# Down-weight sums of the first FFN in every second unit, and an earlier split of a chunk's down block in the second

### Which function is being tuned?

```python
f = swiglu(rmsnorm(h, ffn1_pre_g), ffn1_w_gate, ffn1_w_up, ffn1_w_down)   # first FFN
h = h + 0.5 * rmsnorm(f, ffn1_post_g)
...                                                                    # token mixing, cross-attention
f = swiglu(rmsnorm(h, ffn2_pre_g), ffn2_w_gate, ffn2_w_up, ffn2_w_down)   # second FFN
h = rmsnorm(h + 0.5 * rmsnorm(f, ffn2_post_g), final_norm_g)

def swiglu(x, w_gate, w_up, w_down):
    return (silu(x @ w_gate) * (x @ w_up)) @ w_down
# x: 1024 x 1024, w_gate and w_up: 1024 x 2816, w_down: 2816 x 1024, all float32
```

### What was edited?

In the first FFN the down blocks were loaded and summed in units 1 to 11, one in each. They are now handled in units 1, 2, 4, 6, ..., 20. The load of a down block is issued right behind the load of weights of the unit in which it is summed, and its stores follow the next unit's load. In the second FFN ScalarE splits the down block 0 behind the gate of chunk 0 and no longer ahead of it, and the gate and up block of chunk 2 behind the high part of hidden chunk 0. VectorE splits down block j between `own_hid` and `own_hid_lo` of chunk j, and both halves of the gate and up block of chunk j+2 behind `own_hid_lo`; before, the first of these halves stood ahead of `own_hid_lo`, and down block j+1 behind it.

```diff
--- before.py
+++ after.py
@@ -190,6 +190,9 @@
             products += [(u, 2), (u, 6), (u, 5), (u, 7)] + [(u + 1, 1)] * (u + 1 < UNITS) + [(u, 4), (u, 3)]
         NUMBER = {p: q for q, p in enumerate(products)}
 
+        SUMMED_AT = [1, 2] + list(range(4, UNITS - 1, 2))
+        assert len(SUMMED_AT) == CHUNKS
+
         def left_slot(q):
 
             return (q + LEFTS // 2 - len(products)) % LEFTS
@@ -514,10 +517,10 @@
                 unit_load(u)
                 if u % 2 == 0 and u > 2:
                     lefts_store(u // 2 - 2)
-                if u - 2 < CHUNKS:
-                    rights_store(u - 2)
-                if u - 1 < CHUNKS:
-                    raw_load(u - 1)
+                if u - 1 in SUMMED_AT:
+                    rights_store(SUMMED_AT.index(u - 1))
+                if u in SUMMED_AT:
+                    raw_load(SUMMED_AT.index(u))
 
             def load_resid(m):
                 t = TILES[m]
@@ -677,9 +680,9 @@
                         for s in range(4):
                             hid_sum(u // 2 - 1, s)
                     block_sum(u, m)
-                if u <= CHUNKS:
+                if u in SUMMED_AT:
                     for s in range(4):
-                        down_sum(u - 1, s)
+                        down_sum(SUMMED_AT.index(u), s)
             for s in range(4):
                 hid_sum(CHUNKS - 1, s)
 
@@ -1127,7 +1130,7 @@
             half_hi(own_norm, 2 * NORM3 + 1)
             own_square_h(NORM3, 1)
             load_gains(own_norm, "ffn2_post_g", "final_norm_g")
-            for n in range(N_GU[1], N_DOWN[0] + 1):
+            for n in range(N_GU[1], N_DOWN[0]):
                 next_hi(n)
             act.wait_ge(own_norm["rstd_h"], NORM3 + 1)
             rstd_n = rstd[:, H_COL + 2 * NORM3:H_COL + 2 * NORM3 + 1]
@@ -1140,14 +1143,14 @@
                     act.wait_ge(ffn2["hid"], j - 1)
                 act.activation(own_gate[:, j % 2, :], bank(2 + j % 2)[:, 0:COLS], ACT.Silu, scale=rstd_n)\
                    .then_inc(ffn2["gate"], 1)
-                for n in range(ahead + 3 * j, min(ahead + 3 * j + 2, len(stream))):
+                for n in range(ahead + 3 * j, min(ahead + 3 * j + 2, len(stream))) if j else (N_DOWN[0],):
                     next_hi(n)
                 act.wait_ge(ffn2["turned"], j + 1)
                 if j >= 2:
 
                     act.wait_ge(ring_used, used(N_DOWN[j - 2]))
                 act.activation(own_hid_hi[:, j % 2, :], bank(4 + j % 2)[:, 0:COLS], ACT.Copy).then_inc(ffn2["hid_hi"], 1)
-                for n in range(ahead + 3 * j + 2, min(ahead + 3 * j + 3, len(stream))):
+                for n in range(ahead + 3 * j + 2 * (j > 0), min(ahead + 3 * j + 3, len(stream))):
                     next_hi(n)
             own_square_y(NORM4, 0, ffn2["half"], 1)
             own_square_y(NORM4, 1, ring_used, used(len(stream) - 1))
@@ -1566,7 +1569,6 @@
             rstd_n = rstd[:, H_COL + 2 * NORM3:H_COL + 2 * NORM3 + 1]
 
 
-            ahead = N_DOWN[0] + 1
             next_lo(N_GU[1] + 1)
             for j in range(CHUNKS):
                 dve.wait_ge(ffn2["gate"], j + 1)
@@ -1574,13 +1576,12 @@
                     dve.wait_ge(ffn2["turned"], j - 1)
                 dve.scalar_tensor_tensor(own_hid[:, j % 2, :], bank(2 + j % 2)[:, COLS:2 * COLS], rstd_n,
                                          own_gate[:, j % 2, :], ALU.mult, ALU.mult).then_inc(ffn2["hid"], 1)
-                block_ahead = range(ahead + 3 * j, min(ahead + 3 * j + 3, len(stream)))
-                for n in block_ahead[:1] if j else (N_DOWN[0],):
-                    next_lo(n)
+                if j < CHUNKS - 1:
+                    next_lo(N_DOWN[j])
                 dve.wait_ge(ffn2["hid_hi"], j + 1)
                 dve.tensor_tensor(own_hid_lo[:, j % 2, :], bank(4 + j % 2)[:, 0:COLS],
                                   own_hid_hi[:, j % 2, :].bitcast(F32), ALU.subtract).then_inc(ffn2["hid_full"], 1)
-                for n in block_ahead[1:] if j else block_ahead:
+                for n in (N_GU[j + 2], N_GU[j + 2] + 1) if j + 2 < CHUNKS else (N_DOWN[-1],) if j == CHUNKS - 2 else ():
                     next_lo(n)
             for cb in range(2):
                 own_scaled(NORM4, cb, 0.5)
```

### What does the profiler show before the change?

One profiled execution on the slowest core, in us unless ns is written; L12 is line 12 of the kernel. 1 busy time (PEld: TensorE's weight loads), 2 busy tenths in 40 slices (PEclk: granted clock), 3 DMA queues, 4 the chain that ended last, 5 costly groups with the idle time before them and its releaser, 6 DMA issues.

```text
span 1014.5 us, 12129 instructions; the slowest of 8 cores (1009.9 to 1014.5 us)
## 1 busy us (share of the span) xinstructions
PE 981.2 (97%) x4696; PEld 812.9 (80%) x4696; DVE 610.0 (60%) x559; ACT 477.0 (47%) x623; POOL 331.1 (33%) x284
## 2 busy tenths in 40 slices
PE   3999999999999999999999999999999999999996
PEld 2988788878888888878888888888877788877885
DVE  5895555655555455447463516776374478569885
ACT  6742332333333333344454315653463476468773
POOL 3787687687736426403000000542000002010000
PEclk9999999999999999999999999999999999999998
DMA  8236677676633233276995527432562189999940
GB/s 259 74 116 237 250 280 251 237 277 219 224 138 114 85 113 114 84 237 230 299 307 193 204 83 249 138 132 94 166 208 83 56 290 294 328 344 326 329 148 21
DMA packets 55017, 198.71 MB, mean 196 GB/s; under 512 B 5424, under 2 KB 5936, under 8 KB 45488
## 3 DMA queue, kind: packets, MB, share of 16 engines
q1 hardware_dynamic: 53376, 192.70, 55.8%
q10 hardware_dynamic: 1584, 5.24, 2.0%
HBM read 157.03 MB, written 40.89 MB: 195 GB/s over the span
## 4 chain that ended last, share of the span: by engine, by line
PE 76%; DMA 11%; POOL 6%; DVE 3%; ACT 2%; issue 1%; SPq 1%; ACTq 0%; POOLq 0%
PE ps L1596 23%; PE ps L1598 23%; PE ps L1597 23%; DMA down_steps<-down_raw 5%; DMA down_raw<-in_ffn_w_down 5%; POOL down_sums L672 4%; DMA unit_raw<-in_ffn_w_gate 2%; PE ps L1840 1%; PE ps L1859 1%; PE ps L1851 1%; PE ps L1726 1%; SPq L486 1%; POOL block_sums L625 1%; POOL rights L632 0%; DVE ring_def_r L1169 0%
## 5 line engine op out<-in xcount | busy, mean ns | idle before, releaser
L1596 PE MATMUL ps<-rights,left_ring 128*128 128x512 f32 (+1 forms) x636 | 243.6, 383 | 3.6 <-ACT sum L869 1.7
L1597 PE MATMUL ps<-rights,left_ring 128*128 128x512 f32 (+1 forms) x636 | 242.8, 382 | 0.0
L1598 PE MATMUL ps<-rights,left_ring 128*128 128x512 f32 (+1 forms) x636 | 242.8, 382 | 0.0
L1596 PEld LDWEIGHTS ps<-rights,left_ring 128*128 128x128 f32 x636 | 119.9, 189 | 28.7 <-DVE left_ring L1235 2.6
L1598 PEld LDWEIGHTS ps<-rights,left_ring 128*128 128x128 f32 x636 | 119.8, 188 | 22.8
L1597 PEld LDWEIGHTS ps<-rights,left_ring 128*128 128x128 f32 x636 | 119.8, 188 | 22.7
L1235 DVE TENSOR_TENSOR left_ring<-block_sums,left_ring 128x512 fp32r<-128x512 f32 x84 | 84.2, 1010 | 48.8 <-ACT left_ring L822 48.6
L1235 DVE TENSOR_TENSOR left_ring<-unit_raw,left_ring 128x512 fp32r<-128x512 f32 x63 | 66.8, 1062 | 58.1 <-ACT left_ring L822 58.1
L822 ACT ACTIVATE left_ring<-unit_raw 128x512 fp32r<-128x512 f32 x63 | 39.0, 630 | 120.1 <-PE ps L1598 48.6
L625 POOL TENSOR_TENSOR block_sums<-unit_raw 128x512 f32<-128x512 f32 x42 | 61.8, 1472 | 55.4 <-DVE left_ring L1235 51.8
L822 ACT ACTIVATE left_ring<-block_sums 128x512 fp32r<-128x512 f32 x84 | 52.5, 626 | 38.3 <-PE ps L1598 33.6
(11 more groups left out here) (418 smaller groups left out, 2265.5 us busy)
## 6 DMA issues: line engine op xcount, KB each, us to landing
ring_def<-down_steps SPq DMA_DIRECT2D x25, 512.0 KB, 7.0
unit_raw<-in_ffn_w_gate SPq DMA_DIRECT2D x22, 512.0 KB, 7.3
unit_raw<-in_ffn_w_up SPq DMA_DIRECT2D x22, 512.0 KB, 6.6
down_raw<-in_ffn_w_down SPq DMA_DIRECT2D x11, 1024.0 KB, 6.6
down_steps<-down_sums SPq DMA_DIRECT2D x11, 1024.0 KB, 5.7
down_steps<-hid_sums SPq DMA_DIRECT2D x11, 768.0 KB, 5.1
ring_def<-in_ffn_w_gate_up SPq DMA_DIRECT2D x7, 1024.0 KB, 12.0
ring_gh<-down_steps SPq DMA_DIRECT2D x12, 512.0 KB, 7.2
```

The costliest lines, as they stand in the source:

```text
L1596: pe.matmul(dst, lh, rh, start=first, stop=False, skip_group_check=read_on_the_way)
L1597: pe.matmul(dst, lh, rl, start=False, stop=False, skip_group_check=read_on_the_way)
L1598: return pe.matmul(dst, ll, rh, start=False, stop=last, skip_group_check=read_on_the_way)
```

### What were the times without the change?

| | before |
|---|---|
| median of 3 runs (lowest, highest) | 1035.25 us (1018.09, 1160.56) |
| the profiled execution's own time | 1016.25 us |
| its span on the slowest core | 1014.5 us |
| TensorE matmul busy | 981.2 us (97%) |
| VectorE busy | 610.0 us (60%) |
| ScalarE busy | 477.0 us (47%) |
| GpSimd busy | 331.1 us (33%) |
| `down_sums` on GpSimd, line 672, mean of one | 1331 ns |
| low split of a 128x2048 block on VectorE, line 1169, mean of one | 2268 ns |
| high split of a 128x2048 block on ScalarE, line 758, mean of one | 1871 ns |

### What was expected?

The prediction took TensorE, busy 97% of the span, to bound the kernel in both FFNs. Its terms, 1.3 + 2 = 3.3 us off the profiled 1016.25 us, gave about 1013 us undisturbed, 1015 us likeliest timed, range 1009 to 1030.

### Did it help?

The edit hardly moved the run time (-0.43%).

| | before | after |
|---|---|---|
| median us | 1018.12 (7 runs, lowest 1016.14) | 1013.09 (7 runs, lowest 1012.04) |
| the profiled execution's own time | 1016.25 | 1013.07 |
| spans of the eight cores in it | 1009.9 to 1014.5 | 1007.8 to 1011.3 |

The ratio of after to before is 0.9957, with an interval of 0.9942 to 0.9973: 4.4 us faster (2.7 to 5.9 us), well within 2%. Some runs of either kernel were disturbed and longer, which is why the three runs quoted ahead had a median of 1035.25 us; the ratio leaves them out.

What follows compares the result with a forecast made beforehand.

Steps and rivals of the forecast that it cites:

- TensorE bounds, so only its idle time can be won: Both FFNs: TensorE is busy 97% of the span, so the change wins only its little idle time and removes no matmul.
- Second FFN, 2 us off: Second FFN, 915 to 930 us: most of TensorE's waits for own_hid (1.7 us) and own_hid_lo (0.7 us) goes, say 2 us.
- VectorE's step: Second FFN: two low splits instead of three between own_hid_lo of chunk 0 and own_hid of chunk 1, 2.27 us earlier.
- the first gate comes forward by the 1.87 us of ScalarE's split: Second FFN: ScalarE reaches the first gate one split of 1.87 us earlier.
- most of the 2.4 us: Second FFN: share of TensorE's waits for own_hid (1.7 us) and own_hid_lo (0.7 us) expected to go, say 2 us.
- simply saturated between 915 and 930 us: Second FFN: VectorE is saturated where TensorE waits 1.7 us for own_hid and 0.7 us for own_hid_lo.
- First FFN, 1 to 1.7 us off, taken as 1.3: First FFN: spaced down blocks, issued behind the unit's weights, give SyncE time and win back TensorE's waits, 1 to 1.7 us.
- The sums that move to units 12 to 20 cost nothing: First FFN, units 12 to 20: the moved sums fall where GpSimd is half idle, and cost nothing.
- The way to the other side: Second FFN: later gate and up blocks' first halves, split after the down block, cost 1 us in 9 chunks, near 1024 us.
- The 1015 us named as likeliest: Whole kernel: likeliest timed value, above 1013 us undisturbed, since the lowest timed run of before was 1018.09 us.

### Why was the prediction nearly right in size, and where it was off?

The change made the kernel 4.4 us faster (ratio 0.9957, 0.9942 to 0.9973). The cause is that TensorE, busy 97% of the span, no longer stands for two things: weights that SyncE issued late in the first FFN (four cores keep one such wait, ahead of 90 us), and steps that VectorE and ScalarE reached late at the start of the second. The first FFN's part alone gave 0.9978 (0.9968 to 0.9987), the second FFN's part alone 0.9971 (0.9957 to 0.9985).

*TensorE bounds, so only its idle time can be won.* Right. TensorE's busy time is nearly the same, 981.2 us before and 979.7 us after, as the same 4696 matmuls are made.

*Second FFN, 2 us off.* Right in size. On every core the time from the last summed product of the first FFN to the last square fell from 556.6 to 556.9 us down to 554.5 to 554.6 us, about 2.2 us. With only VectorE's order changed it fell by 1.4 us, with only ScalarE's by 0.8 us: VectorE makes two low splits instead of three between own_hid_lo of chunk 0 and own_hid of chunk 1, and ScalarE no longer splits down block 0 ahead of the first gate. VectorE's step moved as forecast, by one split: own_hid of chunk 1 starts 928.68 - 921.73 = 6.95 us behind own_hid_lo of chunk 0 before and 924.94 - 920.20 = 4.74 us after, 2.2 us sooner. The forecast that the first gate comes forward by the 1.87 us of ScalarE's split failed: from the first matmul of gate and up to own_gate it is 917.35 - 909.49 = 7.86 us before and 915.68 - 908.60 = 7.08 us after, 0.8 us. Before, the load of a function table followed the split at once, with TensorE already done; now ScalarE first waits 0.91 us for TensorE and loads the table behind that, so of the 1.87 us some 0.9 are spent waiting. Its timeline on core 5, after (start us, us, engine line, operation, idle before):

```profile
914.39 1.28 ACT L1144 ACT_TABLE_LOAD   x1 [0.91 <-PE ps L1599]
915.68 0.47 ACT L1144 ACTIVATE own_gate<-ps,rstd 128x256 f32<-128x256 f32 x1
916.06 1.90 ACT L761 ACTIVATE ring_a_r<-ring_gh 128x2048 fp32r<-128x2048 f32 x1
```

The 0.8 us were enough to end the wait of 0.5 us for own_hid of chunk 0. How the 2 us were made up was partly wrong. The prediction took them from the waits for own_hid (1.7 us) and for own_hid_lo (0.7 us), and "most of the 2.4 us". The wait for own_hid_lo kept its 0.7 us, but changed its cause. Before, own_hid_lo waited 1.19 us for own_hid_hi, which ScalarE reached behind two splits. Now own_hid_hi is early (917.86 us), and own_hid_lo stands behind the low split of down block 0, for which ScalarE makes the high split only behind the gate (the last row above). VectorE's timeline, before (core 2) and then after (core 5):

```profile
921.73 0.42 DVE L1581 TENSOR_TENSOR own_hid_lo<-ps,own_hid_hi 128x256 fp32r<-128x256 f32 x1 [1.19 <-ACT own_hid_hi L1149]
```

```profile
918.00 2.29 DVE L1172 TENSOR_TENSOR ring_gh_r<-ring_gh,ring_a_r 128x2048 fp32r<-128x2048 f32 x1 [1.32 <-ACT ring_a_r L761]
920.20 0.42 DVE L1582 TENSOR_TENSOR own_hid_lo<-ps,own_hid_hi 128x256 fp32r<-128x256 f32 x1
```

So VectorE was not simply saturated between 915 and 930 us, as the prediction had it. It was busy for 4.10 us of the first 5 us and 3.81 us of the next 5 us, where it waited for ScalarE, and for all of the last 5 us. On the other hand the two waits for own_hid were worth more than the 1.7 us listed. TensorE's timeline in the kernel before, around the longer one:

```profile
927.40 0.39 PE L1597 MATMUL ps<-ring_k_r,act_hi 128*128 128x512 f32 x1
927.63 0.39 PE L1598 MATMUL ps<-ring_i_r,act_lo 128*128 128x512 f32 x1
929.21 0.44 PE L2022 MATMUL ps<-ident,own_hid 128*128 128x128 f32 x2 [1.19 <-DVE own_hid L1575]
```

Matmuls start every 0.23 us here, though each is shown as 0.39 us long. From start to start the gap is 1.58 us, so 1.58 - 0.23 = 1.35 us were lost where the wait reads 1.19 us. For the shorter one, with starts at 917.54 and 918.39 us, it is 0.85 - 0.23 = 0.62 us where 0.47 us are listed. Together that is 1.97 us of the 2.2 us; the other 0.2 us are not accounted for. The Trainium skill, "Perfetto Trace Analysis", section "Tensor Engine Instruction (MATMUL, LD_WEIGHTS)", says that the end of a matmul in the profile is an estimate and no measurement. The trace agrees: a matmul shown as 0.39 us long is followed by the next after 0.23 us, and the idle time counted from its shown end reads too short.

*First FFN, 1 to 1.7 us off, taken as 1.3.* The mechanism was right, the term probably too small: the part alone gave 2.2 us, with 1.3 us at the very edge of the interval (1.3 to 3.3 us). The first FFN runs in 22 units of about 19 us, and what the change did there is to space the down blocks; that each down load is issued behind its unit's weights, which the prediction names beside it, was already so in the kernel before. With one buffer for down blocks, and one block in every unit from 1 to 11, SyncE had to stand until a block's stores had landed, then issued the next down load, and only then the weights of the next unit. The timeline of core 0 before, SyncE's queue and then ScalarE's first use of the weights:

```profile
92.73 0.34 SPq L480 DMA_DIRECT2D down_raw<-in_ffn_w_down  x1
93.17 0.85 SPq L475 DMA_DIRECT2D unit_raw<-in_ffn_w_gate  x2
```

```profile
102.88 0.63 ACT L822 ACTIVATE left_ring<-unit_raw 128x512 fp32r<-128x512 f32 x1 [7.52 <-DMA unit_raw<-in_ffn_w_gate]
```

After the change these weights go out at 87.38 us, 5.8 us sooner (4.97 us of that lie between the end of the last store's issue, at 87.76 us, and the down load at 92.73 us, which waits for the stores to land), and ScalarE starts on them at 97.97 us. On this core TensorE stood 0.6 us for it, at 105 us. Before, TensorE idled between 90 and 440 us on four of the eight cores, after on none. The term was mis-sized because it was taken from the listed waits of one core in one execution. Even that core lost more than its list: its time from first to last summed product is 383.6 us, 2.8 us above the 380.8 us of a core without any wait, where the three waits add up to 1.7 us. And the time is that of the slowest core, and the late weights hit different cores each time: four traces have a block in each of units 1 to 11 (the kernel before, and three kernels that changed only the second FFN), and their slowest cores take 383.6, 384.0, 384.1 and 384.9 us from first to last summed product, in two traces with the new units (the whole change, and the first FFN's part alone) they take 382.6 and 381.9 us. The difference of the means, 384.2 - 382.3 = 1.9 us, is close to the 2.2 us of the part alone.

A down load right ahead of a unit's weights does no damage by itself. With every down load from unit 4 on put there, but units as in the changed kernel, the weights took 9.6 us to land instead of 5.8, and TensorE still waited in no unit from 5 on; behind 90 us it waited only for unit 4, where SyncE also came late. What a late issue costs with nothing in front was not tried. The Trainium skill, "DMA: Bandwidth & Descriptors", section "Two DMAs through the same engine are not ordered", says that descriptors within one queue of one DMA engine start in order. The 3.8 us more with 1 MB in front agree with that. With the block of unit 2 moved to a later unit no core waited at all, 380.8 us on all eight. So what the changed kernel still loses in the first FFN, up to 1.5 us of listed wait, comes from down blocks in two units in a row, as the kernel before had them in units 1 to 11.

*The sums that move to units 12 to 20 cost nothing.* Right: between 230 and 440 us TensorE idles on no core of the changed kernel.

*The way to the other side, a wait of 1 us in each of 9 later chunks, as the first half of each gate and up block is split after the down block.* It did not come. On the slowest core TensorE is busy for all of 930 to 1000 us, and VectorE, 17.17 of 20 us busy between 960 and 980 us, keeps its lead.

The sum was 3.3 us, and 4.4 us (2.7 to 5.9 us) were measured; of the difference, the term of the first FFN explains 0.9 us (2.2 against 1.3) and that of the second 0.2 us (2.2 against 2). That 1016.25 - 3.3 = 1013 us met the measured 1013.09 us so closely is in part luck: the sum took off 1.1 us too little, from a time near the lowest of the kernel before (1016.14 us in seven runs, median 1018.12). The 1015 us named as likeliest came out 1.9 us too high, as its margin rested on 1018.09 us, the lowest of only three runs.

### What carries over to other kernels?

A queue that issues in program order and stands at a store is a hidden dependency of every load behind it: look at whether it waits for the buffer of a load (it is early) or never does (it is late). Spacing such side work over twice as many units, at the same total, removed the lateness, except where two such units still followed each other. When an engine prepares operands for several consumers in a fixed order, count the preparations between two steps of the bounding engine's chain, and put each preparation directly ahead of its own consumer. Where the time is that of the slowest of eight cores, read a wait's price from all cores, and from start to start of matmuls rather than from the listed wait.

### What did the runs show of the hardware that was not expected?

VectorE's low split of a block sum in the first FFN took 1010 ns at the mean before and 1135 ns after, on the same operands, while GpSimd's block sums went from 1472 to 1366 ns. From the page of the changed kernel, busy us and mean ns of one behind the bar:

```profile
L1238 DVE TENSOR_TENSOR left_ring<-block_sums,left_ring 128x512 fp32r<-128x512 f32 x84 | 94.5, 1135 | 67.1 <-ACT left_ring L825 67.1
...
L628 POOL TENSOR_TENSOR block_sums<-unit_raw 128x512 f32<-128x512 f32 x42 | 57.4, 1366 | 58.8 <-DVE left_ring L1238 58.7
```

It goes with the units in which down blocks are summed: with the first FFN's part alone the split took 1142 ns on core 0, with the second FFN's part alone 1009 ns. The two engines' instructions lie beside each other differently in the two kernels, which may be why; neither that nor a resource in which they meet was tested. VectorE had room for it, 623.6 us busy of 1011.3, so it cost no time here.
